# Attention scores as three fp32r products of high and low parts instead of one fp32 product

### Which function is being tuned?

```python
N_HEADS, QK_DIM, V_DIM, Q_BLOCK = 16, 64 + 32, 64, 128

def causal_block_attention(q, k, v):          # q, k: (1, 16, 512, 96), v: (1, 16, 512, 64)
    scale = 1.0 / math.sqrt(dk)
    def one_block(args):                      # one block of 128 queries
        q_blk, blk_idx = args
        s = jnp.einsum('bhqd,bhkd->bhqk', q_blk, k).astype(jnp.float32) * scale
        s = jnp.where(key_pos[None, :] <= query_pos[:, None], s, NEG_INF)
        p = jax.nn.softmax(s, axis=-1).astype(v.dtype)
        return jnp.einsum('bhqk,bhkd->bhqd', p, v)
```

### Which lines change?

The turned queries and keys are now rounded to fp32r by ScalarE, both of them (`head_turned`), and VectorE computes what the rounding left over, again for both (`head_split`: the PSUM bank times the gain, minus the high part). The low parts lie in unused parts of `a_hi`. Each score product is three products, high times high, high times low and low times high, into one PSUM bank. The banks of the turned queries and keys are free when VectorE is done, and the scores wait for that.

```diff
-        qk_t = scratch("qk_t", [QK, 2, 2, SEQ], F, 64)
+        qk_t = scratch("qk_t", [QK, 2, 2, SEQ], R, 64)
+        qk_lo = [a_hi[0:QK, 0:2, :], a_hi[0:QK, 5:7, :]]
...
                 for i, src in enumerate((q_n, k_n)):
-                    b = open_bank(("ht", i, h))
+                    b = open_bank(("ht", i, h), freed_by=(qk_split, 2 * h + i + 1))
...
-                m = pe.matmul(b[:, 0:(t + 1) * P], qk_t[:, h % 2, 0, t * P:t * P + P],
-                              qk_t[:, h % 2, 1, 0:(t + 1) * P], start=True, stop=True)
+                q, k = slice(t * P, t * P + P), slice(0, (t + 1) * P)
+                hi, lo = qk_t[:, h % 2], qk_lo[h % 2]
+                pe.matmul(b[:, k], hi[:, 0, q], hi[:, 1, k], start=True, stop=False)
+                pe.matmul(b[:, k], hi[:, 0, q], lo[:, 1, k], start=False, stop=False)
+                m = pe.matmul(b[:, k], lo[:, 0, q], hi[:, 1, k], start=False, stop=True)
...
-            def q_turned(h):
-
-                release(("ht", 0, h), act.activation(qk_t[:, h % 2, 0, :], at(("ht", 0, h))[0:QK, :], ACT.Copy,
-                                                     scale=gcol[:, 0:1]))
+            def head_turned(h):
+
+                for i in range(2):
+                    act.activation(qk_t[:, h % 2, i, :], at(("ht", i, h))[0:QK, :], ACT.Copy, scale=gcol[:, i:i + 1])\
+                       .then_inc(qk_copied, 1)
...
-            def k_turned(h):
-
-                release(("ht", 1, h), v.tensor_scalar(qk_t[:, h % 2, 1, :], full(v, ("ht", 1, h))[0:QK, :],
-                                                      gcol[:, 1:2], None, ALU.mult))
+            def head_split(h):
+
+                for i in range(2):
+                    v.wait_ge(qk_copied, 2 * h + i + 1)
+                    b = full(v, ("ht", i, h))[0:QK, :]
+                    v.scalar_tensor_tensor(qk_lo[h % 2][:, i, :], b, gcol[:, i:i + 1],
+                                           qk_t[:, h % 2, i, :].bitcast(F), ALU.mult, ALU.subtract)\
+                     .then_inc(qk_split, 1)
```

More of the change, by code:

```diff
@@ L258, in program @@
         inv_made = sem("inv_made")
+        qk_copied = sem("qk_copied")
+        qk_split = sem("qk_split")
         group_rows = sem("group_rows")
@@ L1319, in _ @@
                 if n == 2 * HC - 1:
-                    q_turned(0)
-                    q_turned(1)
+                    head_turned(0)
+                    head_turned(1)
                 for t in range(TT):
@@ L1356, in _ @@
                 if h + 2 < NH:
-                    q_turned(h + 2)
+                    head_turned(h + 2)
             act.wait_ge(*closed(("o", NH - 1)))
@@ L2005, in _ @@
                 if n == 2 * HC - 1:
-                    k_turned(0)
-                    k_turned(1)
+                    head_split(0)
+                    head_split(1)
                 for t in range(TT):
@@ L2037, in _ @@
                 if h + 2 < NH:
-                    k_turned(h + 2)
+                    head_split(h + 2)
                 v.wait_ge(prob_ready, (h + 1) * TT)
```

### What does the profiler show before the change?

The page is one execution under the profiler, slowest core; times in us unless marked ns, Lnnn a source line. Parts: engine busy times, 40 slices in busy tenths (PEclk is TensorE's granted clock), DMA queues, the critical chain, the costliest instruction groups (busy, mean ns, idle before and its releaser), DMA issues.

```text
span 1911.6 us, 22662 instructions
## 1 busy us (share of the span) xinstructions
PE 1812.7 (95%) x9038; PEld 1516.4 (79%) x9038; DVE 818.8 (43%) x1430; ACT 652.8 (34%) x1102; POOL 698.2 (37%) x315
## 2 busy tenths in 40 slices
PE   6889999899999699999999999998999999999999
PEld 5777878688788478878988888877878898888887
DVE  3686779769856714502311011134766331011111
ACT  3133235226254322222422222245655342222221
POOL 4222334325444230033344444433460244534342
PEclk9999999899999798999999999998999999999999
DMA  9322234354545345622332323322200133332332
GB/s 224 67 78 67 78 108 144 115 161 133 176 121 184 116 176 187 227 68 76 111 98 90 99 88 101 93 69 74 82 23 1 56 99 94 94 99 88 100 94 83
DMA packets 236793, 202.73 MB, mean 106 GB/s; under 512 B 39952, under 2 KB 197776, under 8 KB 234640
## 3 DMA queue, kind: packets, MB, share of 16 engines
q1 hardware_dynamic: 231968, 173.64, 30.4%
q10 hardware_dynamic: 4720, 27.64, 4.0%
HBM read 175.55 MB, written 25.69 MB: 105 GB/s over the span
## 4 chain that ended last, share of the span: by engine, by line
PE 79%; DVE 14%; ACT 3%; DMA 3%; issue 1%; POOL 0%; DVEq 0%; SPq 0%; ACTq 0%
PE ps L356 12%; PE ps L358 12%; PE ps L357 12%; PE ps L380 9%; PE ps L382 9%; PE ps L381 9%; PE ps L411 2%; PE ps L413 2%; PE ps L412 2%; DMA rec<-s_records 2%; PE ps L776 2%; PE ps L795 2%; PE ps L687 1%; PE ps L786 1%; PE ps L436 1%
## 5 line engine op out<-in xcount | busy, mean ns | idle before, releaser
L907 POOL TENSOR_TENSOR w_lo<-w_raw,w_hi 128x1024 fp32r<-128x1024 f32 (+4 forms) x284 | 670.4, 2371 | 1175.8 <-ACT w_hi L1023 1175.3
L356 PE MATMUL ps<-a_hi,w_hi 128*128 128x512 f32 (+1 forms) x1184 | 443.6, 375 | 10.8 <-DVE q_t L1655 6.3
L358 PE MATMUL ps<-a_hi,w_lo 128*128 128x512 f32 (+1 forms) x1184 | 441.6, 373 | 0.0
L357 PE MATMUL ps<-a_lo,w_hi 128*128 128x512 f32 (+1 forms) x1184 | 441.6, 373 | 0.0
L1023 ACT ACTIVATE w_hi<-w_raw 128x1024 fp32r<-128x1024 f32 (+4 forms) x284 | 284.6, 1015 | 271.7 <-DMA w_raw<-in_ffn_w_gate_up_dram 71.9
L356 PEld LDWEIGHTS ps<-a_hi,w_hi 128*128 128x128 f32 x1184 | 223.9, 189 | 51.8 <-issue 6.7
L358 PEld LDWEIGHTS ps<-a_hi,w_lo 128*128 128x128 f32 x1184 | 223.8, 189 | 39.2
L357 PEld LDWEIGHTS ps<-a_lo,w_hi 128*128 128x128 f32 x1184 | 223.8, 189 | 38.6
L1896 DVE TENSOR_TENSOR ev<-ps,xh 128x512 f32<-128x512 f32 x44 | 30.4, 692 | 417.6 <-PE ps L358 397.6
L380 PE MATMUL ps<-w_hi,h_hi 128*128 128x512 f32 x476 | 190.6, 400 | 11.1 <-DVE h_lo L1390 8.6
L382 PE MATMUL ps<-w_hi,h_lo 128*128 128x512 f32 x476 | 189.4, 398 | 0.0
(11 more groups left out here) (338 smaller groups left out, 2412.3 us busy)
## 6 DMA issues: line engine op xcount, KB each, us to landing
w_raw<-in_ffn_w_gate_up_dram SPq DMA_DIRECT2D x88, 512.0 KB, 3.8
rec<-s_records ACTq DMA_DIRECT2D x16, 1440.0 KB, 6.2
w_raw<-in_w_up_dram SPq DMA_DIRECT2D x44, 512.0 KB, 4.0
w_raw<-in_ffn_w_down_dram SPq DMA_DIRECT2D x40, 512.0 KB, 3.6
s_records<-stage SPq DMA_DIRECT2D x16, 928.0 KB, 6.1
w_raw<-in_w_in_dram SPq DMA_DIRECT2D x20, 512.0 KB, 4.1
w_raw<-in_w_down_dram SPq DMA_DIRECT2D x20, 512.0 KB, 4.4
w_raw<-in_ssm_w_glu_dram SPq DMA_DIRECT2D x16, 512.0 KB, 3.6
```

The lines of the kernel that those rows point to most:

```text
L356: pe.matmul(bank, wh, xh_, start=first, stop=False)
L357: pe.matmul(bank, wh, xl_, start=False, stop=False)
L358: return pe.matmul(bank, wl, xh_, start=False, stop=last)
L907: pool.tensor_tensor(w_lo[:, n % RING, 0:w], w_raw[:, n % RING, 0:w], w_hi[:, n % RING, 0:w].bitcast(F), ALU.subtract).then_inc(lo_made, 1)
```

### How long did it take before?

| what | value |
|---|---|
| median of three runs | 1910.47 us |
| the profiled execution's own time | 1913.36 us |
| its span | 1911.6 us |
| busy over the span: TensorE, VectorE, ScalarE, GpSimd | 95%, 43%, 34%, 37% |
| stretch of the heads in the timeline | about 1387 to 1490 us |
| busy in 1426 to 1446 us: TensorE, VectorE, ScalarE | 20.00, 13.52, 11.39 us of 20.00 |
| granted clock of TensorE in 1426 to 1446 us | 1.00 |
| start of a score product to start of TensorE's next work, pass at 1437 us: 128, 256, 384, 512 keys | 0.28, 0.43, 0.65, 0.86 us |
| four transposes of probabilities, start to start of the next work | 0.44 us |
| twenty matmul records of `head_out`, busy | 2.1 to 2.2 us |

### Faster or slower?

The edit cost 0.6% of the run time.

| kernel | median | runs |
|---|---|---|
| before | 1912.03 us | 4 (1909.74 to 1915.1) |
| after | 1923.81 us | 4 (1922.71 to 1924.57) |

The changed kernel takes 1.006 times as long, with a 95% interval of 1.0043 to 1.0078: slower by about 12 us, with 8 to 15 us inside the interval. The profiled execution after took 1922.71 us (span 1920.8), 9.35 us more than the profiled one of before.

The account below looks back on a forecast made before the run. TensorE was taken to bound the heads before, with the longer chain of copies and splits making it wait after. Waits of 7.4 us, plus about 1 at the start, minus 0.7 at the end, gave +7.7: 1918 us, range 1911.5 to 1925.

Parts of the forecast that it names:

- TensorE is the limit of a pass before: In the heads before the change, TensorE has no gap worth naming and a pass takes 6.37 us.
- Three fp32r products are cheaper than one fp32 product: Score products of a head: 1.88 us instead of 2.22, 0.34 us less; 5.5 us off if nothing else moved.
- The last row maximum begins at 2.75 us after the first score product: In a pass of the heads, the last row maximum can begin at about 2.75 us, before the change 3.09.
- TensorE waits about 0.9 us a pass: Before the next head's scores, TensorE waits for copies and splits; pass 6.9 us instead of 6.37, 7.4 us over 14 passes.
- Start and end of the heads: Further ScalarE and VectorE operations ahead of the first head add about 1 us; the last two heads give 0.7 back.
- The strongest way to the other side: In the heads, copies and splits fit behind the values' product, shorter scores count in full: 1905 us; chance of faster 0.08.

### Why was the prediction right?

The main cause, shown by the runs: at the end of each pass the next head's scores had to wait for a copy on ScalarE and, behind it, two subtractions on VectorE, one after the other, and that made TensorE wait 0.88 us in each of 14 passes, against 0.24 us that the cheaper products save there. With the copies and subtractions alone, and the old fp32 products, a pass of one head takes 7.27 us; with the new products alone, and neither the second copy on ScalarE nor the subtractions, it takes 6.10; it was 6.37 before, and is 7.01 with both. The time went from 1912.03 to 1923.81 us, 1.006 times (1.0043 to 1.0078). 1918 us had been forecast, slower, with a range of 1911.5 to 1925, so direction and range held, and the shift of 7.7 us was too small (11.8 between the medians, 9.35 between the two profiled executions).

- **TensorE is the limit of a pass before: right.** With nothing but its score products shortened, the pass fell by what they save, from 6.37 to 6.10 us, and the kernel to 0.9973 of its time.
- **Three fp32r products are cheaper than one fp32 product: right in direction, mis-sized.** The forecast was 0.34 us a head, from 0.45 ns a column at 384 columns and 0.33 us for the narrowest; the products alone gave 0.27 us a pass, and in the changed kernel they gave 0.24. In an unbroken row at the first head the four cost 0.29, 0.41, 0.53 and 0.69 us (starts at 1386.42, 1386.71, 1387.12, 1387.65 and 1388.34), 1.92 us and close to the 1.88 forecast. Between the transposes of a pass less of that arrives: from the first score product to the turning of queries and keys TensorE took 3.33 us before and takes 3.09 after. Measured as the forecast measured the old products, from the start of a score product to the start of TensorE's next work, the four even save next to nothing: 0.36, 0.44, 0.62 and 0.78 us, 2.20 in all, stand beside 0.28, 0.43, 0.65 and 0.86, 2.22 in all. The rest of the 0.24 us comes from the transposes of probabilities between them, which pass to the next work after 0.89 us in all and not 1.11. Why they do is not shown.
- **The last row maximum begins at 2.75 us after the first score product: it begins at 2.85.** This is the same mis-sized term: the forecast let it come 0.34 us earlier than the 3.09 of before, and it came 0.24 earlier. It is the step that was off in the forecast of a pass, because every later one hangs on it: first copy at 4.80 us (forecast 4.70), subtractions at 5.51 (5.43), scores at 7.01 to 7.02 (6.90). The lengths of the links between them were right within 0.1 us. One was right by a slip: two subtractions of 0.75 us each, one after the other from 5.43 on, end at 6.93, and the forecast said 6.85; the two took 1.41 us together, which is what 6.85 allowed for.
- **TensorE waits about 0.9 us a pass: right**, 0.88 us from the starts. A pass of 6.9 us was forecast and 7.01 measured. The forecast put 0.53 us on each of 14 passes, 7.4 us; in the traces thirteen whole passes cost 8.23 us, 0.63 each, and the fourteenth wait falls into the piece ahead of them, which is longer by 0.41.
- **Start and end of the heads: both terms were too large.** The forecast took 1 us for the further operations of ScalarE and VectorE ahead of the first head. At the start of the heads they kept TensorE from nothing: its first score product follows the product before it after 0.17 us in both traces (1386.94 to 1387.11 before, 1386.25 to 1386.42 after), and it comes no later than before. It took 0.7 us back for the last two heads, which wait for nothing; from the last scores that wait to the end of the heads it is 10.12 us after and 10.37 before, 0.25 less.
- **Not forecast: a spell at the lower clock.** In the profiled execution one pass late in the heads ran partly at 1.2 GHz and took 1.57 us longer. The trace of the kernel with the old products and the whole chain has no such pass after the first ones, nor have those of the kernel with the new products alone and of the one whose keys' high part VectorE makes. So a wait of 0.88 us a pass doesn't bring it on every time; what does, and how often it occurs in the changed kernel stays open. One trace can't tell how much of the 11.8 us between the medians is due to it, and where the 2.4 us between those and the 9.35 of the profiled executions come from isn't shown.
- **The strongest way to the other side, that the chain fits behind the values' product, at 1905 us:** it doesn't. What it would have brought is seen in the kernel without the chain, 1908.74 us beside 1914.99 of the kernel before (ratio 0.9973, 0.9955 to 0.9991).

From 256 keys on, each further 128 columns of an fp32 score product cost 0.21 to 0.22 us before the change (0.43, 0.65 and 0.86 us for 256, 384 and 512 keys). An fp32r product in an unbroken row at the first head grew by 0.05 us from 384 to 512 columns (0.177 to 0.230 us), a quarter of that. The Trainium skill, FP8 and Floating Point Precision, section TensorE Precision Notes, says that true fp32 takes four passes through the array. The trace agrees.

The narrow fp32r products, of 128 columns with a weight load each, stood 0.11 us apart (1441.13 and 1441.24). The Trainium skill, TensorE: Matmul & The Clock Gate, section LDWEIGHTS (loading the stationary operand), puts a weight load at its columns divided by 1.2, in ns, which gives an estimate of 107 ns for 128 columns. The trace agrees with a load as their floor, but no run here varied the load by itself, so that it is the load is not shown.

### What carries over to other kernels?

When an operand is split into high and low parts to save passes on TensorE, price the making of the parts as a chain, from the last thing ahead of it on each engine to the first product that reads it, and compare it with the work that TensorE has left to hide it. Here 0.24 us saved a pass stood against 0.88 us of chain outside TensorE's work, although in the heads before the change (1426 to 1446 us) VectorE was idle for 32% of the time and ScalarE for 43%. Moving one copy to the engine that was idle while the other was still busy, and making that operand's low part first, took 0.58 us of the pass back with every operation kept (7.01 to 6.43 us); but with 1912.69 us and a ratio of 0.9996 even that only made up for the loss.

### What did the runs show of the hardware that was not expected?

- An fp32r product that is 128 columns wide costs 0.11 us in a row of its kind, twice the 0.05 us by which a product grows from 384 to 512 columns (0.177 to 0.230 us). Three of them (0.29 us in a row, 0.36 between transposes) cost no less than the one fp32 product that they replace (0.28 us).
- Between transposes most of what the fp32r products save isn't seen in the products. The four groups of products with their transposes took 3.09 us instead of 3.33, but only 0.02 of these 0.24 us lie between the start of a score product and the next transpose; 0.22 lie between the start of a transpose and TensorE's next product.
- The granted clock can fall in the middle of a regular stretch. TensorE had been busy for 0.82 of each 4 us or more, as in the passes before and after it, when it fell for some 3 us near 1470 us; no other trace of these kernels has this after the first passes of the heads.
